# Feed-forward products of a float32 split: two accumulation banks in turn instead of one after the other

## The edit

Where both banks of a pair take the same step, the three products of that step now alternate between the banks: gate and up of one chunk, or two neighbouring output chunks of the down product. The first chunk of a layer (`up_first`) keeps its order. The number of matmuls and weight loads is the same. Two things go with it: `up` waits for both weight halves before its first matmul, and both `half_used` counts of a chunk come at its two last matmuls.

```diff
                 if free is not None:
                     pe.wait_ge(hid_done, free)
-                for e in range(2):
-                    hi, lo = half(j + e, i)
-                    for k in range(DC):
-                        ins = three(pe, ps[:, 2 * (c % 2) + e, 0:n], hi[:, k * P:(k + 1) * P], lo[:, k * P:(k + 1) * P],
-                                    xh[:, k, 0:n], xl[:, k, 0:n], k == 0, k == DC - 1)
+                weights = [half(j + e, i) for e in range(2)]
+                banks = [ps[:, 2 * (c % 2) + e, 0:n] for e in range(2)]
+                for k in range(DC):
+                    ends = two_banks(banks, weights, k, (xh[:, k, 0:n], xl[:, k, 0:n]), k == 0, k == DC - 1)
+                for ins in ends:
                     ins.then_inc(half_used, 1)
+
+            def two_banks(banks, weights, k, moving, start, stop):
+
+                cut = slice(k * P, (k + 1) * P)
+                for of, x_ in ((0, 0), (0, 1), (1, 0)):
+                    ends = [pe.matmul(bank, halves[of][:, cut], moving[x_], start=start and of == x_, stop=stop and of == 1,
+                                      skip_group_check=True) for bank, halves in zip(banks, weights)]
+                return ends
...
                 hi, lo = half(j, i)
-                for at, d in enumerate((4, 5, 6, 7, 0, 1, 2, 3) if hidden else range(DC)):
+                for d in (4, 6, 0, 2) if hidden else (0, 2, 4, 6):
                     if hidden and d in (0, 2):
                         pe.wait_ge(hid_done, hidden - 1 + d // 2)
-                    ins = three(pe, ps[:, d, 0:n], hi[:, d * P:(d + 1) * P], lo[:, d * P:(d + 1) * P],
-                                hh[:, f, 0:n], hl[:, f, 0:n], bool(hidden), last)
-                    if last and d < DC - 1:
-                        ins.then_inc(banks_full, 1)
-                ins.then_inc(half_used, 1)
+                    cuts = [slice((d + e) * P, (d + e + 1) * P) for e in range(2)]
+                    for wt, x_, start, stop in ((hi, hh, bool(hidden), False), (hi, hl, False, False), (lo, hh, False, last)):
+                        ends = [pe.matmul(ps[:, d + e, 0:n], wt[:, cut], x_[:, f, 0:n], start=start, stop=stop, skip_group_check=True)
+                                for e, cut in enumerate(cuts)]
+                    for e, ins in enumerate(ends):
+                        if last and d + e < DC - 1:
+                            ins.then_inc(banks_full, 1)
+                ends[-1].then_inc(half_used, 1)
```

## What the kernel has to compute

```python
def swiglu(x, w_gu, w_down):
    gate, up = jnp.split(x @ w_gu, 2, axis=-1)        # D_MODEL 1024, D_FF 2816
    return (jax.nn.silu(gate) * up) @ w_down

def ffn_sublayer(x, shift, scale, gate, w_gu, w_down, g, b):
    y = swiglu(modulate(x, shift, scale), w_gu, w_down)
    return deepnorm_residual(x, MACARON_WEIGHT * gate * y, g, b)
```

## The kernel as it stood

| what | value |
|---|---|
| median time | 3372.5 us (three runs, 3372.24 to 3381.32) |
| span of the profiled execution (its own time is not listed apart from the three runs) | 3371.7 us |
| PE busy | 3122.9 us, 93% |
| PE weight load busy | 2461.5 us, 73% |
| DVE busy | 1644.8 us, 49% |
| ACT busy | 1060.6 us, 31% |
| PE share of the chain that ended last | 67% |

### Profiler output for the unedited kernel

One profiled execution on the slowest core, in us unless ns is written; L12 is line 12 of the kernel. 1 busy time (PEld: TensorE's weight loads), 2 busy tenths in 40 slices (PEclk: granted clock), 3 DMA queues, 4 the chain that ended last, 5 costly groups with the idle time before them and its releaser, 6 DMA issues.

```text
span 3371.7 us, 42243 instructions
## 1 busy us (share of the span) xinstructions
PE 3122.9 (93%) x17344; PEld 2461.5 (73%) x17344; DVE 1644.8 (49%) x2602; ACT 1060.6 (31%) x1635; POOL 10.1 (0%) x41
## 2 busy tenths in 40 slices
PE   8889999988999899998988887999999999987998
PEld 7668876766887588884445777468886888855898
DVE  1545486255458733423965666163335424224555
ACT  1433375234337622222022111042224222132333
POOL 0000000000000000000000000000000000000000
PEclk9999999999999999998987889899999999998999
DMA  6447797444779522223122000322221322220352
GB/s 228 161 165 274 269 359 270 149 156 190 287 283 354 225 100 100 89 98 125 63 92 96 26 26 33 130 100 100 89 99 63 112 98 89 87 75 0 142 183 100
DMA packets 69107, 479.31 MB, mean 142 GB/s; under 512 B 7376, under 2 KB 10832, under 8 KB 11728
## 3 DMA queue, kind: packets, MB, share of 16 engines
q1 hardware_dynamic: 67616, 473.16, 37.8%
q10 hardware_dynamic: 1328, 3.87, 0.3%
HBM read 475.95 MB, written 1.05 MB: 141 GB/s over the span
## 4 chain that ended last, share of the span: by engine, by line
PE 67%; PEld 9%; DVE 8%; issue 6%; ACT 5%; PEldq 3%; DMA 2%; ACTq 0%; DVEq 0%; SPq 0%
PE ps L538 18%; PE ps L539 17%; PE ps L540 17%; PEld ps L530 8%; PE ps L530 2%; PE ps L1471 1%; PE ps L1759 1%; DMA ring<-in_moe_up 1%; PE ps L2069 1%; ACT w_hi L551 1%; PE ps L1486 1%; PE ps L2085 1%; ACT area L1021 1%; ACT area L846 1%; PE ps L1767 1%
## 5 line engine op out<-in xcount | busy, mean ns | idle before, releaser
L559 DVE TENSOR_TENSOR w_lo<-ring,w_hi 128x1024 fp32r<-128x1024 f32 x552 | 670.6, 1223 | 701.6 <-ACT w_hi L551 695.6
L551 ACT ACTIVATE w_hi<-ring 128x1024 fp32r<-128x1024 f32 x552 | 582.0, 1058 | 911.0 <-PE ps L540 764.3
L538 PE MATMUL ps<-x_hi,w_hi 128*128 128x512 f32 (+1 forms) x1408 | 515.3, 366 | 22.3 <-DVE x_lo L922 12.5
L539 PE MATMUL ps<-x_lo,w_hi 128*128 128x512 f32 (+1 forms) x1408 | 513.7, 365 | 0.0
L540 PE MATMUL ps<-x_hi,w_lo 128*128 128x512 f32 (+1 forms) x1408 | 513.7, 365 | 0.0
L538 PEld LDWEIGHTS ps<-x_hi,w_hi 128*128 128x128 f32 x1408 | 268.3, 191 | 68.0 <-issue 22.9
L530 PE MATMUL ps<-HM,ring 128*128 128x256 f32 (+1 forms) x928 | 299.3, 484 | 9.2 <-ACTq L962 3.6
L539 PEld LDWEIGHTS ps<-x_lo,w_hi 128*128 128x128 f32 x1408 | 268.3, 191 | 41.5
L540 PEld LDWEIGHTS ps<-x_hi,w_lo 128*128 128x128 f32 x1408 | 268.0, 190 | 41.8
L530 PEld LDWEIGHTS ps<-HM,ring 128*128 128x128 f32 x928 | 178.3, 193 | 127.2 <-issue 107.8
L538 PE MATMUL ps<-h_hi,w_hi 128*128 128x512 f32 (+1 forms) x704 | 255.2, 362 | 0.0
(11 more groups left out here) (404 smaller groups left out, 4557.3 us busy)
## 6 DMA issues: line engine op xcount, KB each, us to landing
ring<-in_moe_up SPq DMA_DIRECT2D x128, 1024.0 KB, 5.6
ring<-in_ff_up SPq DMA_DIRECT2D x88, 1024.0 KB, 4.8
ring<-in_ada SPq DMA_DIRECT2D x72, 1024.0 KB, 4.9
ring<-in_moe_down SPq DMA_DIRECT2D x64, 1024.0 KB, 5.5
ring<-in_ff_down SPq DMA_DIRECT2D x44, 1024.0 KB, 4.7
ring<-in_w_in SPq DMA_DIRECT2D x14, 1024.0 KB, 6.3
ring<-in_even_in SPq DMA_DIRECT2D x10, 1024.0 KB, 5.0
ring<-in_w_o SPq DMA_DIRECT2D x8, 1024.0 KB, 8.0
```

The lines of the kernel that those rows point to most:

```text
L538: pe.matmul(dst, hi, xh, start=start, stop=False, skip_group_check=True)
L539: pe.matmul(dst, hi, xl, start=False, stop=False, skip_group_check=True)
L551: act.activation(w_hi[:, j % HALVES, :], ring[:, u % SLOTS, (j % 2) * D:(j % 2 + 1) * D], ACT.Copy)\
L559: dve.tensor_tensor(w_lo[:, j % HALVES, :], ring[:, u % SLOTS, (j % 2) * D:(j % 2 + 1) * D], w_hi[:, j % HALVES, :].bitcast(F32), ALU.subt ...
```

## On the chip

The edit hardly moved the run time (+0.42%).

The changed kernel takes 3395.9 us (median of 8 runs, 3387.38 to 3401.14), the kernel before 3380.24 us (8 runs, 3372.24 to 3384.08): ratio 1.0042, 95% interval 1.0029 to 1.0055. It is slower, by some 14 us. The profiled execution took 3396.55 us (span 3394.5 us). Its span is 22.8 us longer than that of the profiled execution before; 5.9 of these lie ahead of the first feed-forward layer, where the two kernels have the same code. So the traces are compared from the first feed-forward matmul on.

A forecast was written before the change was run, and what follows sets the result against it. The prediction took PE's matmul rate as the bound in the feed-forward layers. It summed 4.5 + 3.8 + 1.6, less 0.6 us, to about +9.5 us and predicted 3382 us, range 3374 to 3388.

The forecast's parts named there:

- The rate of the matmuls: Feed-forward matmuls on PE: starts stay 0.227 us apart for 512 columns, 0.12 us for 256; no gain in the rate.
- The strongest way to the other side: 13 ns come from two matmuls in a row on one bank; some 6,000 give back up to 80 us.
- The main cause: PE stands before the down product: 0.75 us in six segments, 4.5 us; for 256 tokens 1.9 us in two, 3.8 us.
- The ends of the layers: VectorE gets its first full bank after five matmuls, not three: 0.45 us later, 1.6 us over four layers.
- The sum: Over the feed-forward layers: 4.5 + 3.8 + 1.6, less 0.6 us, taken as about +9.5 us.
- 0.6 us wait that exists already: A wait already in the kernel before, taken off the added time as minus 0.6 us.
- the later splits finish in time for 256 tokens: Inside the loops the later weight splits still finish in time, narrowly for 256 tokens.
- The base: Time of the whole kernel before, taken as 3372.5 us, the median of three runs.
- The likeliest of its three outcomes: Whole kernel's time within 0.3% of the kernel before: chance 0.46, against 0.11 for faster and 0.43 for slower.

## Afterwards

### Why the prediction was half right, and where it failed

**The rate of the matmuls: right.** The prediction read from the trace before that a step into a new bank costs what a step within a bank costs, and expected no gain. With all of up and down alternated, 512-column matmuls still start 0.227 us apart and 256-column ones 0.12 us, at full granted clock. The strongest way to the other side, 80 us back, had nothing in it. The Trainium skill (TensorE: Matmul & The Clock Gate, section "Back-to-back issue gap") gives, for the isolated matmul at full clock, columns over 2.4 GHz plus 2.5 ns, 216 ns for 512 columns, and some 131 ns for a stream of weight loads and matmuls. These fp32r matmuls, each with its weight load, measure 227 ns, 13 ns over the columns, whichever bank comes next: neither figure holds for them, and the measurement decides.

**The main cause: right, and nearly right in size.** The kernel is slower mainly because PE now stands before the down products: 8.7 us of the 16.9 us by which the traces differ from the first feed-forward matmul on. Alternating gate and up makes gate ready with the chunk instead of halfway through it. Silu, a weight split on ScalarE and one on VectorE then stand between the chunk's end and the hidden chunk that the down product waits for. The prediction had 0.75 us in each of six segments, 4.5 us, and 1.9 us in each of two, 3.8 us. Measured: 0.83 and 0.54 us of standing in the two segments of a 512-token layer, which with the slower matmuls right after it lengthen their down products by 0.96 and 0.67 us, 4.9 us for three layers; 1.96 and 1.68 us of standing in the 256-token layer, 2.07 and 1.78 us with what follows, 3.85 us. The standing alone is 7.8 us where 8.3 were forecast; that the whole, 8.7 us, comes so near is in part luck, since the slower matmuls were in no term. Giving the count late (and waiting for both weight halves) without touching the order of one matmul cost a ratio of 1.0035 (1.0023 to 1.0048), of the 1.0042 and 1.0048 of the whole change; making the product ahead of the splits took the stands away, and with the old matmul order the kernel was back at 1.0001 (0.9989 to 1.0012).

**The ends of the layers: right.** That VectorE gets its first full bank 0.45 us later in a 512-token layer measured 0.44 us, 1.6 us over the four layers. Alternating the down product alone cost 1.0012 (1.0000 to 1.0024).

**The sum: one term missing, one with the wrong sign.** The terms as written (4.5, 3.8 and 1.6, less 0.6) make 9.3 us, not the 9.5 that were used. From the first feed-forward matmul to the end the changed kernel takes 2225.3 us, the kernel before 2208.4 us: 16.9 us (by the medians of all runs the change costs 15.7 us). The stands make 8.7 of them and the later bank passes 1.6. Two steps of the prediction failed.

The first is that it had nothing for TensorE's clock. Some 5.5 us go with it: 0.7 us at the starts of the first and third layer, and 4.8 us in projections, attention and norms that the change doesn't touch. Between the first and second layer the kernel takes 684.5 us instead of 682.6 us, between the third and the 256-token layer 214.8 instead of 211.1 us (each with 0.44 us of the bank pass in it), the latter at a granted clock of 0.90 instead of 0.92, with 44.4 instead of 34.1 us at 1.2 GHz. Some 60 matmuls of the attention in that stretch make most of it, 13.24 us at a clock of 0.76 instead of 10.18 us at 1.00. In these stretches two traces of the changed kernel put the lower clock in the same places, and two of the kernel before in others, again the same in both.

The second is the "0.6 us wait that exists already", which it took off. That is the wait at the third chunk of the 256-token layer. `up` now waits for both weight halves, the second of which VectorE makes behind the hidden chunk, and the chunk starts 14.94 us into the layer instead of 13.90 us. It starts at 14.93 to 14.95 us in all five traces of kernels with the new wait and at 13.9 us in the three without it. So this term is plus 1.0 us, not minus 0.6 us; that the later splits finish in time for 256 tokens holds only behind this chunk.

**The base: wrong.** The prediction added its 9.5 us to 3372.5 us, the median of three runs of which one was 3381.32. Over 8 runs the kernel before has 3380.24 us. That is 7.7 of the 13.9 us between the forecast and the measured time, more than the 6.2 us that the terms of the change missed; on a base of 3380.24 us the same sum gives 3389.7 us. The spread goes with the granted clock of single runs: among 23 further runs of the kernel before, one of 3372.04 us had 0.958 and one of 3383.91 us had 0.954, and the code ahead of the first feed-forward layer, the same in all kernels, spread over 13 us in eight traces. A range of 14 us on one low median was too narrow and too low, and three runs spread over 9 us could have shown it. The likeliest of its three outcomes, a time within 0.3%, had 0.46 and didn't come; slower by over 0.3%, which came, had 0.43.

**What stays open.** Whether the alternation lowers the clock by itself, or any edit moves work against the moments at which the clock changes, isn't settled. For the first: a kernel that alternates was slower than its partner that doesn't, by more than the waits explain. The changed kernel is 4.3 us slower than the one with the late count alone, where 1.6 us are explained; with the product made ahead of the splits, the kernel that alternates is 7.8 us slower than the one that doesn't, each against its own runs of the kernel before, where again 1.6 us are (but two measurements of one and the same kernel lay 2.6 us apart). Against it: from the second chunk of each layer on, where the alternation is, the granted clock is 1.00 in both traces of the changed kernel. And the three stretches between the layers moved without any alternation too. They last 912.2 us in both traces of the kernel before, 913.4 us with the late count alone and 915.1 us with the product ahead as well; with the bank passes taken off, some 916 us where the down product alternates alone or the product goes ahead, and 917 us in both traces of the changed kernel. The traces show that the places of the lower clock there are the same in two executions of a kernel, not what fixes them. The Trainium skill (the same page, "Part 1: The HAM clock gate") says that the chip's activity windows run free of the kernel, and that the same kernel meets them differently from run to run; the stretch before the first feed-forward layer agrees, 1160.6 to 1173.7 us in eight traces of unchanged code, while the stretches between the layers, equal in both traces of the kernel before and in both of the changed one, show that this doesn't hold all the way through.

### What to carry to other kernels

Before interleaving two accumulations, look in the trace whether a step into another bank is shorter than a step within one; where it isn't, nothing is to be had, and the first of the two results is ready later by half the work. Then write down what stands between the later signal and the next wait on it, in the order of each engine's queue: here one weight split ahead of the product made the stand, and putting the product first removed it. A matmul that has to wait for two operands instead of one starts with the later of them: look which engine makes that one, and behind what. When a few microseconds matter, take the base from many runs, compare their granted clocks, and compare two traces stretch by stretch, those with unchanged code too.

### What the runs showed of the hardware

- fp32r matmuls back to back cost their columns at 2.4 GHz plus 13 ns (0.227 us for 512, 0.12 us for 256), with weights reloaded each time, the same whether the next one adds into the same bank or into another.
- A stand of 0.83 us lengthened the down product by 0.96 us: the matmuls right after it are slower (0.57 us for the next two instead of 0.45 us), with no change of the granted clock.
- The level of TensorE's clock in code far behind a change can move with it, and reproducibly: 211.1 us at 0.92 in both traces of the one kernel, 214.8 us at 0.90 in both of the other, most of it in one piece of 10.18 us at 1.00 and 13.24 us at 0.76.
- What a lower clock costs depends on the matmuls on which it falls: the kernel that only gives the count late takes 211.5 us for the same stretch, also at 0.90, with PE busy 168.9 us and not 172.2 us.
